# An encoder layer's first stage: x and k transposed by DMA, the norm of x split over two engines

## The edit

The transposes of x and of k leave TensorE: SP issues one transposing DMA per tile from the normed x into hT, and one from k (padded from 96 to 128 columns per head) into KT. With them go the copies out of PSUM, on VectorE (hT) and ScalarE (KT). GpSimd norms the first 512 columns of x, ScalarE the other 512. The transposes of q move to the bank that k's used, ps_t2, so that they no longer share one with the compressed q and kv. The next stages wait for the DMAs and for V in place of ScalarE's copy.

```diff
-        KT = BIGb[0:96, 1]....rearrange("p (h s) -> p h s", s=S)
+        KT128 = BIGb[:, 1]....rearrange("p (h s) -> p h s", s=S)
+        KT = KT128[0:96]
...
-                Ktm = [sb2(f"Ktm{i}", [128, 8, 96], BF16) for i in range(2)]
-                ps_trh = ps2("ps_trh", [128, D], BF16)
+                Ktm = [sb2(f"Ktm{i}", [128, 8, 128], BF16) for i in range(2)]
...  # sp1
-                    for t in range(NT):
-                        if t >= 3:
-                            Y.wait_ge(g_xn, t - 2)
+                    for t in range(3):
                         Y.dma_start(out=xt[t % 3][:], in_=x_d[tk(t), :]).then_inc(d_x[t % 3], 16)
+                    for step in range(NT + 5):
+                        t = step - 5
+                        if 0 <= t < NT:
+                            Y.wait_ge(v_Kn, t + 1)
+                            Y.wait_ge(g_Kr, t + 1)
+                            Y.dma_start_transpose(out=KT128[:, :, tk(t)], in_=Ktm[t % 2][:].rearrange("p h d -> p (h d)")).then_inc(d_KT[t % 2], 16)
+                        t = step
+                        if 0 <= t < NT:
+                            Y.wait_ge(g_xn, t + 1)
+                            Y.wait_ge(a_xn, t + 1)
+                            Y.dma_start_transpose(out=hT[:, :, tk(t)], in_=xn[t % 2][:]).then_inc(d_hT[t % 2], 16)
+                        t = step + 3
+                        if t < NT:
+                            Y.dma_start(out=xt[t % 3][:], in_=x_d[tk(t), :]).then_inc(d_x[t % 3], 16)
...  # pe1: k's and x's transposes go, q's change their bank
-                            for h in range(8):
-                                ins = T.transpose(ps_t2[0:96, tk(h)], Ktm[t % 2][:, h, :], ident_b[:])
-                            ins.then_inc(p_Kt, 1)
...
-                            T.wait_ge(a_cT, min(NT, t + 3))
...
-                                ins = T.transpose(ps_t[0:96, tk(h)], Qtm[t % 2][:, h, :], ident_b[:])
+                                ins = T.transpose(ps_t2[0:96, tk(h)], Qtm[t % 2][:, h, :], ident_b[:])
...
-                            T.wait_ge(v_hT, t + 1)
+                            T.wait_ge(d_hT[t % 2], 16 * (t // 2 + 1))
...
-                                ins = T.transpose(ps_trh[:, tk(dc)], xn[t % 2][:, tk(dc)], ident_b[:])
...
-                            if t >= 3:
-                                T.wait_ge(v_QT, t - 2)
...  # act1
-                            A.copy(KT[:, :, tk(t)], ps_t2[0:96, :].rearrange("p (h k) -> p h k", k=128)).then_inc(a_KT, 1)
...  # act1, after the squares of k and q of tile step - 4
+                        t = step
+                        if 0 <= t < NT:
+                            A.wait_ge(v_rx, t + 1)
+                            if t >= 2:
+                                A.wait_ge(d_hT[t % 2], 16 * (t // 2))
+                            A.mul(xn[t % 2][:, XH:D], xt[t % 3][:, XH:D], rx[:, t:t + 1]).then_inc(a_xn, 1)
...  # dve1
-                            V.tensor_copy(hT[:, :, tk(t)], ps_trh[:].rearrange("p (c k) -> p c k", k=128)).then_inc(v_hT, 1)
...
-                                V.wait_ge(p_Kt, t - 1)
+                                V.wait_ge(d_KT[t % 2], 16 * (t // 2))
...  # pool1
+                        G.memset(Ktm[i][:, :, 96:128], 0.0).then_inc(g_ones, 1)
...
-                                G.wait_ge(p_trh, t - 1)
-                            G.tensor_tensor(xn[t % 2][:], xt[t % 3][:], rx[:, t:t + 1].to_broadcast([128, D]), ALU.mult).then_inc(g_xn, 1)
+                                G.wait_ge(d_hT[t % 2], 16 * (t // 2))
+                            G.tensor_tensor(xn[t % 2][:, 0:XH], xt[t % 3][:, 0:XH], rx[:, t:t + 1].to_broadcast([128, XH]), ALU.mult).then_inc(g_xn, 1)
...  # pe2, and likewise sp2, dve2 and pool2
-                    T.wait_ge(a_KT, NT)
+                    T.wait_ge(d_KT[0], 8 * NT)
+                    T.wait_ge(d_KT[1], 8 * NT)
+                    T.wait_ge(a_V, NT)
```

More of the change, by code:

```diff
@@ L87, in build_nc @@
         BIGb = BIG[:].bitcast(BF16)
-        KT = BIGb[0:96, 1].rearrange("p a b -> p (a b)").rearrange("p (h s) -> p h s", s=S)
+        KT128 = BIGb[:, 1].rearrange("p a b -> p (a b)").rearrange("p (h s) -> p h s", s=S)
+        KT = KT128[0:96]
         ident_f = BIG[:, 0, 15, 0:128]
@@ L129, in build_nc @@
         d_wB, v_wB = sem("d_wB"), sem("v_wB")
-        v_QT, a_KT, v_mixE = sem("v_QT"), sem("a_KT"), sem("v_mixE")
+        v_QT, d_KT, v_mixE = sem("v_QT"), [sem("d_KT0"), sem("d_KT1")], sem("v_mixE")
         phS = ExitStack()
@@ L151, in build_nc @@
                 xt = [tab(2 * i, 2) for i in range(3)]
+                XH = 512
                 xn = [sb2(f"xn{i}", [128, D], BF16) for i in range(2)]
@@ L183, in build_nc @@
                 d_wA, d_wq, d_x = sem("d_wA"), sem("d_wq"), [sem(f"d_x{i}") for i in range(3)]
-                a_ss, a_rx, v_rx, g_xn, p_trh, v_hT = sem("a_ss"), sem("a_rx"), sem("v_rx"), sem("g_xn"), sem("p_trh"), sem("v_hT")
+                a_ss, a_rx, v_rx, g_xn, a_xn, d_hT = sem("a_ss"), sem("a_rx"), sem("v_rx"), sem("g_xn"), sem("a_xn"), [sem("d_hT0"), sem("d_hT1")]
                 a_inv, v_r, g_eq, a_rq, v_gqk = sem("a_inv"), sem("v_r"), sem("g_eq"), sem("a_rq"), sem("v_gqk")
@@ L188, in build_nc @@
                 a_sk, a_sq, a_V, v_rk, v_rq, v_rqr = sem("a_sk"), sem("a_sq"), sem("a_V"), sem("v_rk"), sem("v_rq"), sem("v_rqr")
-                v_qn, v_Kn, g_Kr, g_Qr, p_Kt, p_Qt, g_ones = (sem("v_qn"), sem("v_Kn"), sem("g_Kr"), sem("g_Qr"), sem("p_Kt"),
-                                                              sem("p_Qt"), sem("g_ones"))
+                v_qn, v_Kn, g_Kr, g_Qr, p_Qt, g_ones = sem("v_qn"), sem("v_Kn"), sem("g_Kr"), sem("g_Qr"), sem("p_Qt"), sem("g_ones")
                 def sp1():
-                    for t in range(NT):
-                        if t >= 3:
-                            Y.wait_ge(g_xn, t - 2)
+                    for t in range(3):
                         Y.dma_start(out=xt[t % 3][:], in_=x_d[tk(t), :]).then_inc(d_x[t % 3], 16)
+                    for step in range(NT + 5):
[12 more added lines that the diff above has]
+                            Y.dma_start(out=xt[t % 3][:], in_=x_d[tk(t), :]).then_inc(d_x[t % 3], 16)
                 def pool_set():
@@ L227, in pe1 @@
                         if 0 <= t < NT:
[L228 to L231, removed]
-                            for h in range(8):
-                                ins = T.transpose(ps_t2[0:96, tk(h)], Ktm[t % 2][:, h, :], ident_b[:])
-                            ins.then_inc(p_Kt, 1)
-                        t = step - 6
-                        if 0 <= t < NT:
                             T.wait_ge(v_qn, t + 1)
                             T.wait_ge(g_Qr, t + 1)
-                            T.wait_ge(a_cT, min(NT, t + 3))
                             if t > 0:
@@ L275, in pe1 @@
                             ins.then_inc(p_A, 1)
[L276 to L281, removed]
-                                ins = T.transpose(ps_trh[:, tk(dc)], xn[t % 2][:, tk(dc)], ident_b[:])
-                            ins.then_inc(p_trh, 1)
                         t = step - 3
@@ L312, in act1 @@
                             A.activation(rx[:, t:t + 1], ssx[:, t:t + 1], AF.Sqrt, bias=epsb[:, 0:1]).then_inc(a_rx, 1)
-                        t = step - 6
-                        if 0 <= t < NT:
-                            A.wait_ge(p_Kt, t + 1)
-                            A.copy(KT[:, :, tk(t)], ps_t2[0:96, :].rearrange("p (h k) -> p h k", k=128)).then_inc(a_KT, 1)
                         t = step - 4
@@ L359, in dve1 @@
                             V.wait_ge(v_gqk, 1)
-                            V.tensor_scalar(QT[0:96, t // 4, :, tk(t % 4)], ps_t[0:96, :].rearrange("p (h k) -> p h k", k=128), gqk[0:96, 0:1], None, ALU.mult).then_inc(v_QT, 1)
+                            V.tensor_scalar(QT[0:96, t // 4, :, tk(t % 4)], ps_t2[0:96, :].rearrange("p (h k) -> p h k", k=128), gqk[0:96, 0:1], None, ALU.mult).then_inc(v_QT, 1)
                         t = step
@@ L371, in dve1 @@
                             V.tensor_reduce(ssq[:, t, :], scrq[:].rearrange("p (h d) -> p h d", d=96), AX.X, ALU.add).then_inc(v_rq, 1)
-                        t = step - 1
-                        if 0 <= t < NT:
-                            V.wait_ge(p_trh, t + 1)
-                            V.tensor_copy(hT[:, :, tk(t)], ps_trh[:].rearrange("p (c k) -> p c k", k=128)).then_inc(v_hT, 1)
                         t = step - 4
@@ L419, in pool1 @@
                         G.memset(Vt[:, t, :, 64:65], 1.0).then_inc(g_ones, 1)
+                    for i in range(2):
+                        G.memset(Ktm[i][:, :, 96:128], 0.0).then_inc(g_ones, 1)
                     for step in range(NT + 7):
@@ L429, in pool1 @@
                             if t >= 2:
-                                G.wait_ge(p_Kt, t - 1)
+                                G.wait_ge(d_KT[t % 2], 16 * (t // 2))
                             if t > 0:
@@ L703, in sp2 @@
```

(12 more changed lines are left out.)

## The computation

```python
def hybrid_layer(x, ...):
    h = rms_norm(x, ln_mix_g)
    proj = h @ w_in
    c_q, c_kv, k_pe, z, xbc, dt_raw = jnp.split(proj, split_idx, axis=-1)
    attn = mla_attention(c_q, c_kv, k_pe, ...)
    ...

def mla_attention(c_q, c_kv, k_pe, ...):
    q = (rms_norm(c_q, q_a_norm_g) @ w_uq).reshape(b, s, 8, 96)
    kv = (rms_norm(c_kv, kv_a_norm_g) @ w_ukv).reshape(b, s, 8, 64 + 64)
    k_nope, v = jnp.split(kv, [64], axis=-1)
    k = jnp.concatenate([k_nope, k_pe_h], axis=-1)      # k_pe is shared by the heads
    q = rms_norm(q, q_norm_g)
    k = rms_norm(k, k_norm_g)
    q = concat(q[..., :64], apply_rope(q[..., 64:], cos, sin))
    k = concat(k[..., :64], apply_rope(k[..., 64:], cos, sin))
    ...  # softmax attention over q, k, v
```

## The kernel as it stood

| what | before |
|---|---|
| time, median of 3 runs | 1115.61 us (1113.21 to 1116.28) |
| the profiled execution's own time | 1114.27 us |
| its span, slowest core | 1112.9 us |
| PE / DVE / ACT / POOL busy, 75 to 100 us | 16.24 / 19.37 / 19.50 / 22.22 us of 25 |
| DMA share in 25 us pieces, from 0 to 150 us | 0.74, 0.67, 0.52, 0.27, 0.08, 0.01 |
| granted TensorE clock, 75 to 100 us | 0.93 |
| first matmuls of two q projections in a row (L255) | start at 101.70 and 108.73 us |
| hT transposes by DMA in a later stage, issue to landing | 2.8 / 2.8 / 14.5 us (min / median / max) |
| first matmuls of the attention (L572) | 154.07 us |

### Profiler output for the unedited kernel

How to read it: one execution, slowest core, us unless ns; L and a number is a source line. 1 busy time by engine, 2 the same in 40 slices (tenths; PEclk the granted TensorE clock), 3 DMA queues, 4 the chain that set the end, 5 groups by cost and what they waited for, 6 DMA issues and landing times.

```text
span 1112.9 us, 24102 instructions; the slowest of 8 cores (1105.1 to 1112.9 us)
## 1 busy us (share of the span) xinstructions
PE 996.4 (90%) x7406; PEld 528.6 (47%) x7406; DVE 533.5 (48%) x1010; ACT 579.1 (52%) x1129; POOL 433.8 (39%) x598
## 2 busy tenths in 40 slices
PE   0767569999999998697899979999999999999998
PEld 0444345555556666454555534444444444444443
DVE  4677851242242332436977722717171717171717
ACT  2677669999999998646645546020303030303030
POOL 6888850000060000035979856150515051505050
PEclk9998969999999998887989999999999999999999
DMA  7722000000030000013446590813131313121007
GB/s 125 158 81 77 1 2 2 2 2 2 2 40 2 2 2 2 2 29 48 92 95 128 124 159 17 125 28 46 31 47 29 45 32 46 30 44 33 1 10 294
DMA packets 53854, 56.70 MB, mean 51 GB/s; under 512 B 28770, under 2 KB 39266, under 8 KB 53732
## 3 DMA queue, kind: packets, MB, share of 16 engines
q0 software_dynamic: 18736, 23.56, 14.6%
q1 hardware_dynamic: 34996, 31.58, 11.0%
HBM read 64.02 MB, written 8.39 MB: 65 GB/s over the span
## 4 chain that ended last, share of the span: by engine, by line
PE 64%; DVE 16%; POOL 9%; issue 7%; DMA 2%; ACT 1%; DVEq 0%; POOLq 0%; ACTq 0%; SPq 0%
DVE s_BIG L1485 12%; PE p_ps_l L572 10%; PE p_ps_z L1454 9%; PE p_ps_o L647 6%; PE p_psX L585 5%; PE p_ps_y L1454 4%; PE p_ps_yo L1454 4%; PE p_ps_o L1016 3%; POOL s_xn L472 3%; PE p_ps_o L1115 2%; PE p_ps_o L1117 2%; PE p_ps_o L1470 2%; PE p_ps_st L1470 2%; PE p_psC L610 2%; PE p_psC L619 1%
## 5 line engine op out<-in xcount | busy, mean ns | idle before, releaser
L669 ACT ACTIVATE s_PT<-p_ps_l 128x512 bf16<-128x512 f32 x512 | 276.3, 609 | 16.5 <-PE p_ps_l L572 12.6
L572 PE MATMUL p_ps_l<-s_QT,s_BIG 96*128 96x512 bf16 x512 | 199.2, 390 | 6.6 <-ACT s_PT L669 4.8
L914 POOL TENSOR_TENSOR s_QT<-s_t 128x512 bf16<-128x512 bf16 x128 | 132.7, 1038 | 116.5 <-ACT s_t L908 111.9
L908 ACT ACTIVATE s_t<-p_ps_z 128x512 bf16<-128x512 f32 x64 | 38.1, 596 | 263.9 <-PE p_ps_z L1454 259.2
L647 PEld LDWEIGHTS p_ps_o<-s_Vt,s_PT 128*128 128x128 bf16 x2048 | 124.7, 98 | 94.4 <-issue 11.4
L647 PE MATMUL p_ps_o<-s_Vt,s_PT 128*128 128x65 bf16 x2048 | 148.0, 195 | 0.4 <-ACT s_PT L669 0.4
L1485 DVE SCALAR_TENSOR_TENSOR s_BIG<-p_ps_st,s_ss,s_BIG 128x512 f32<-128x512 f32 x64 | 47.9, 749 | 204.0 <-PE p_ps_st L1470 199.0
L835 POOL TENSOR_SCALAR s_ssa<-s_ssa 128x4 f32<-128x4 f32 x4 | 0.9, 229 | 282.3 <-DVE s_attn L765 282.3
L1485 DVE SCALAR_TENSOR_TENSOR s_BIG<-p_ps_o,s_ss,s_BIG 128x512 f32<-128x512 f32 x128 | 95.1, 749 | 11.3 <-PE p_ps_o L1470 0.5
L585 PE MATMUL p_psX<-s_hT,s_wB 128*128 128x512 bf16 x256 | 97.1, 379 | 2.5 <-DVE s_TAB L794 2.5
L1213 ACT ACTIVATE s_Et<-p_ps_z 128x512 bf16<-128x512 f32 x64 | 38.1, 597 | 47.7 <-PE p_ps_z L1099 47.4
(11 more groups left out here) (264 smaller groups left out, 1940.4 us busy)
## 6 DMA issues: line engine op xcount, KB each, us to landing
s_BIG<-x SPq DMA_DIRECT2D x16, 512.0 KB, 3.7
s_xt<-x SPq DMA_DIRECT2D x16, 512.0 KB, 4.9
out<-s_BIG SPq DMA_DIRECT2D x16, 512.0 KB, 3.3
s_QT<-w_up POOLq DMA_DIRECT2D x8, 512.0 KB, 8.6
s_QT<-w_dn POOLq DMA_DIRECT2D x8, 512.0 KB, 9.0
s_wup<-w_up POOLq DMA_DIRECT2D x4, 1024.0 KB, 10.0
s_wdn<-w_dn POOLq DMA_DIRECT2D x4, 1024.0 KB, 9.7
s_wB<-w_in POOLq DMA_DIRECT2D x8, 256.0 KB, 12.8
```

Source lines behind the costliest of these rows:

```text
L572: T.matmul(ps_l[step % NPL][:], lhsT=KT[:, h, tk(kt)], rhs=QT[0:96, qc, h, :], start=True, stop=True).then_inc(p_L, 1)
L669: A.activation(PT[i % NPT][:], ps_l[i % NPL][:], AF.Exp, scale=1.0).then_inc(a_E, 1)
L908: A.activation(rl[iu % 2], psU[iu % 4][:], AF.Relu).then_inc(a_rl, 1)
L914: G.tensor_tensor(actT(iu % 4, iu // 4 % 4), rl[iu % 2], rl[iu % 2], ALU.mult).then_inc(g_act, 1)
```

## Expected

GpSimd was taken to set the pace where the change acts, with a second ring close behind. 1115.6 - 12 (faster steps) + 3 (late transposes) = 1106.6 us; predicted 1107 us, 8 in 10 between 1098 and 1117.

## Measured

The kernel needs nearly the same time, 0.25% more.

| | before | after |
|---|---|---|
| time, median of 20 runs each | 1116.20 us | 1118.13 us |
| ratio to before, 95% interval | | 1.0025 (1.0013 to 1.0036) |
| span of the profiled run's slowest core | 1112.9 us (core 3) | 1115.2 us (core 4) |
| first norms to attention: the norm of tile 8 starts | 72.7 us | 74.6 us |
| from there to the norm of tile 15 | 51.6 us | 47.4 us |

What follows compares the result with a forecast made beforehand.

Steps and rivals of the forecast that it cites:

- GpSimd's norm sets the pace: First stage: GpSimd's chain takes 7.35 us per tile, 1.89 us of it the norm; halving its columns takes some 0.94 us per step.
- A second ring: q projection, squares, reductions, root, reciprocal, scaling of q, next q projection: 7.03 us in one tile, taken to bound steps near 6.6 us.
- 16 x 0.75 = 12 us: Gain over the first stage's 16 tiles, at 0.75 us per step, instead of the 15 us if nothing else stepped in.
- The two buffers forgive more than a step of that, and I take off some 3 us: Transposes issued at about 40 to 57 us come late behind the weights; the buffers absorb most, leaving a loss of some 3 us.
- TensorE loses sixteen transposes a tile; neither was on the chain: TensorE's lost transposes and VectorE's lost 0.69 us hT copy were both off the chain, so neither entered the sum.
- The strongest way to the other side: Transposes, x and weights keep DMA queues behind most of the stage; step about 7.8 us, 1122 us; slower in all 0.17.
- my two cases: The forecast of 1107 us, and the opposite case of 1122 us with DMA queues behind for most of the stage.
- k's last transpose is hidden: End of the first stage: q closes it, not k, so k's last transpose should be hidden; no size given.

## Review

### Why the prediction was wrong

The prediction said 1107 us (1098 to 1117) and faster with 0.70; the kernel took 1118.1 us against 1116.2, a loss of 0.25% (ratio 1.0025, 1.0013 to 1.0036). **The main cause: the x transposes that moved to DMA meet the second stage's weight loads on the same 16 DMA engines, at 32 to 59 us, and TensorE's projection waits for them, 7.8 us on average over the cores.** A transposing DMA that lands in 2.8 us otherwise took a median of 15.1 us there on the slowest core and 6.4 to 11.2 us on the others. With only the weight loads moved to the end of the stage that wait fell to 1.5 us, and the changed kernel took 1112.5 us, 0.24% faster than before; the same move in the kernel before changed nothing (1116.5 us).

- **GpSimd's norm sets the pace, and halving it takes the step from 7.35 to about 6.6 us: right.** The norm fell from 1983 to 1040 ns, and the steady steps came to 6.6 to 6.8 us.
- **A second ring through VectorE and ScalarE, from one q projection to the next, stops the step at 6.6 us: the number is right, the reason in part.** In the changed kernel that ring paces most cores. But with the norm split and nothing else changed the step is 6.6 us too, and there the steady chain of six of the eight cores runs through GpSimd, whose own step is 7.35 - 0.85 = 6.50 us with the norm at 1.04 in place of 1.89 us. That both come out near 6.6 us is luck.
- **"16 x 0.75 = 12 us": the size was too large.** The split alone, with all transposes left on TensorE, took 1107.8 us, a ratio of 0.9926 or 8.3 us less than before. It gained 4.4 us up to tile 8 and 5.1 us from there to tile 15, and gave 1.3 us back in the tail, where no norm is left to be made lighter.
- **"The two buffers forgive more than a step of that, and I take off some 3 us": this is the step that failed.** The term of 3 us for the transposes that come late was too small: it cost 6.4 us. I saw that the DMA engines were full of weights from 40 to 57 us and counted on the buffers. But the two buffers of the normed x only let its writers run ahead; the projection needs hT of that very tile and stands still until it lands. And a landing of up to 18.3 us is longer than two steps of 6.6 us, so that the writers stood still as well: on the slowest core TensorE waited 10.2 us for hT, GpSimd 2.7 and ScalarE 7.8. The 6.4 us: the norm of tile 8 starts at 74.6 us in the changed kernel and at 68.2 us with the split alone, whose weights are issued at the same step (means of the cores). It grew through the queue's order: SyncE's issues took up to 8.00 us instead of 1.23, and the next x and the next transpose stood behind them.
- **"TensorE loses sixteen transposes a tile; neither was on the chain", a term put at nothing: wrong in effect.** The way from the last norm to the attention grew from 30.6 to 34.5 us. Putting the transposes back as dead work, the weights late, took the kernel from 1112.5 to 1109.6 us and that way from 33.3 to 31.1 us. Why is open. The mean granted clock in this tail is lower without the transposes: 0.77 to 0.80 in the five kernels with them on TensorE, 0.68 to 0.71 in the three without. But core by core it hardly moves the tail: in the changed kernel 34.8 and 34.9 us on the two cores at 0.60 and 34.2 to 34.3 us on the three at 0.78. Another thing goes with the tail's length better: how long VectorE's three sums of squares per tile (of the compressed q and kv and of k_pe) take beside GpSimd's rope products. In the kernel before, the tail is 29.3 to 29.6 us on the three cores where they take 0.89 us per tile and 31.2 to 31.4 us on the five where they take 1.24 to 1.65 us; in the changed kernel they take 1.79 us on average. It doesn't explain all either: with dead transposes and early weights they take 1.77 us and the tail is 32.7 us.
- **The strongest way to the other side, DMA queues behind for most of the stage and 1122 us: the right mechanism, the wrong extent.** The queues were behind for tiles 3 to 6 and then caught up; the steady steps kept their gain. So the result lies between my two cases.
- **k's last transpose is hidden: right.** The stage still ends in q's chain.

In sum, from the split's 1107.8 us to the change's 1118.1 us lie 10 us, where the prediction's sum had 3 us for the transposes, and the attention starts 9.9 us later: 6.4 us of it is lost up to the norm of tile 8, where the transposes meet the weights, 0.9 in the steps to tile 15 and 2.6 in the tail. What stays open: how much of the 6.4 us would remain without the weights in the way, since moving them also frees 5.3 us of GpSimd's time (the split alone with late weights was not run), and what makes the tail longer. The transposes without the split had the lowest clock in the tail (0.68) and yet only 31.5 us there. And why the two parts' ratios don't add is only argued: a faster step asks for the same transfers in less time.

The Trainium skill bears on the main cause. "DMA: Bandwidth & Descriptors", section "Queues, rings and completion order", says that each DMA engine takes turns between the queue rows that have work, a packet at a time. This case's traces agree as far as they go: 14888 packets under 512 B, most of them the transposes' (1322 before), shared the engines with 2210 packets of the weights' queue, and both were late together (an hT transpose 15.1 us against 2.8 with the weights late, a load of wB 18.3 us against 12.8 in the kernel before). No run here shows the order of single packets.

### What to carry to other kernels

Before a transpose moves from TensorE to DMA, look at what else the DMA engines carry in the very microseconds in which it will be issued, and at who waits for its result: the buffers ahead of it let its writer run on, they don't help its reader. Of a change with two parts, time each alone: here one part was worth -0.74% and the other cost +0.48%. Work off the critical path on TensorE is not always free to remove: put it back as dead work and time it (here 3 us). And before a lower granted clock is called the cause of a longer stretch, compare the cores of one run: here cores at 0.60 and at 0.78 differed by 0.6 us in a tail that had grown by 3.9 us.

### What the runs showed of the hardware that was not expected

Sixteen transposes per tile whose results nobody reads made a kernel faster, 1109.6 against 1112.5 us, with the granted clock up from 0.83 to 0.89 at 100 to 120 us. That the clock gained the time is not shown.

VectorE's and GpSimd's small operations lengthen when they coincide. The timeline of the kernel after at 100 us, and then the same VectorE lines of the kernel before (start us, us):

```profile
100.54 1.00 POOL L437 TENSOR_TENSOR s_qtmp<-s_qr,s_BIG 128x256 f32<-128x256 f32 x1 [0.58 <-DVE s_qr L380]
...
100.88 0.81 DVE L395 SCALAR_TENSOR_TENSOR s_scrb<-s_ctm 128x128 bf16<-128x128 bf16 x1
...
101.50 0.78 POOL L438 TENSOR_TENSOR s_qtmp<-s_qr,s_BIG 128x256 f32<-128x256 f32 x1
...
101.62 0.71 DVE L397 SCALAR_TENSOR_TENSOR s_scrb<-s_kpe 128x32 bf16<-128x32 f32 x1
```

```profile
94.62 0.29 DVE L404 SCALAR_TENSOR_TENSOR s_scrb<-s_ctm 128x128 bf16<-128x128 bf16 x1
...
94.83 0.19 DVE L406 SCALAR_TENSOR_TENSOR s_scrb<-s_kpe 128x32 bf16<-128x32 f32 x1
```

The faster step moved VectorE's sums of squares next to GpSimd's rope products. From 75 to 125 us the three sums took 653 + 806 + 482 = 1941 ns per tile against 416 + 287 + 188 = 891 ns before, and the rope product 848 ns against 731. These are the slowest cores. Over all cores, from the norm of tile 8 to that of tile 15, the sums take 1.87 us against 1.15: in the kernel before they already take 1.33 to 1.60 us on four cores. With the split alone they take 1.85 to 1.86 us on three cores and 1.01 to 1.16 us on the other five, and these cores show what it costs: 6.7 us a step on the three, 6.5 to 6.6 us on the five. So the overlap makes 0.1 to 0.2 us of the step, and the floor of 6.6 us stands mostly without it. The Trainium skill, "SBUF — State Buffer", section "SBUF: two separate sides", says that VectorE and GpSimd share a pair of ports as an exclusive lock, which a VectorE operation with two SBUF inputs asks for as well, against a GpSimd operation that reads SBUF. The trace agrees: the lengthened operations read two SBUF inputs, and in the rows above each ends within 0.15 us of the GpSimd product beside it (101.69 after 101.54 us, 102.33 after 102.28 us).
